# Two rows instead of four between the softmax units of tile 1, four instead of six between the sample's, scaling on ScalarE, and the sample's routing on both partition halves

## The diff under test

In tile 1, VectorE no longer scales the probabilities by gate over sum: it writes the four factors, and ScalarE multiplies (`p_scale`). The two `yield`s between the factors and the next unit's maxima and after them become none, so that a unit has two rows instead of four. The sample is treated alike (`s_scale`), with four rows per unit instead of six. In the second norm, one row stands between the mean square and the reciprocal, and two between the second and third column section. The sample's 8 heads are routed as 4 heads on each partition half in one part instead of two, so that the scores for heads 4 to 7 are written to partitions 64 to 127, and the copies that spread the result over the halves (`sample_experts`) are gone.

```diff
-        N_PARTS, FIRST_PART = [4, 4, 2], [0, 4, 8]
+        N_PARTS, FIRST_PART, N_HEADS = [4, 4, 1], [0, 4, 8], [PH, PH, HH]
@@ ScalarE
+            def p_scale(u):
+                act.wait_ge(s_pg, N_PG + u - 7)
+                for k in range(4):
+                    v = Pp[:, u % 2, k // 2, (k % 2) * 256:(k % 2 + 1) * 256]
+                    last = A(v, v, copy, scale=sm[:, u % 2, k:k + 1])
+                last.then_inc(s_pn, 1)
             p_exp(8)
             for u in range(8, 16):
                 t, gp, r = UNITS[u]
+                p_scale(u)
                 if u < 15:
                     p_exp(u + 1)
                 act.wait_ge(s_T, u + 1)
...
+            def s_scale(b):
+                act.wait_ge(s_pg, N_PG + 8 + b + 1)
+                for k, (lo, hi) in enumerate(SPANS):
+                    v = Ps[:, b % 2, lo:hi]
+                    last = A(v, v, copy, scale=sm[:, b % 2, k:k + 1])
+                last.then_inc(q_pn, 1)
...
                 if b + 1 < DB:
                     kt_out(b + 1)
+                s_scale(b)
+                if b + 1 < DB:
                     s_exps(b + 1)
                 act.wait_ge(q_T, b + 1)
...
                 A(QPT_12[:, 2 * i:2 * i + 2, 0:192], src, copy).then_inc(s_qA, 1)
-                A(QPT_12[:, 2 * i:2 * i + 2, 192:256], src[:, :, 128:192], copy).then_inc(s_qA, 1)
@@ TensorE
-            for k in range(8):
-                pe.wait_ge(s_qA, 4 + min(4 * k + 4, 16))
+            for k in range(4):
+                pe.wait_ge(s_qA, 4 + min(2 * k + 2, 8))
...
+            for k in range(4, 6):
+                for i in range(4):
+                    for half in range(2):
+                        hp = 8 * half + 4 * (k - 4) + i
+                        last = mm(PS[64 * half:64 * half + 64, k, i * 128:(i + 1) * 128], QPT_12[:, hp, 128:192], skT[:, hp % 2 * PH + hp // 2, :],
+                                  start=True, stop=True, tile_position=(0, 64 * half))
+                last.then_inc(s_scp, 1)
@@ VectorE, p_norm
+                if t == 1:
+                    V.tensor_tensor(s4, s4, gate, ALU.mult).then_inc(s_pg, 1)
+                    return
                 link(V.tensor_tensor(s4, s4, gate, ALU.mult))
                 for k in range(4):
-                    v = (Pp if t else Pp0)[:, u % 2, k // 2, (k % 2) * nk:(k % 2 + 1) * nk]
+                    v = Pp0[:, u % 2, k // 2, (k % 2) * nk:(k % 2 + 1) * nk]
                     last = V.tensor_scalar(v, v, sm[:, u % 2, k:k + 1], None, ALU.mult)
@@ VectorE, smp_norm
-                link(last)
-                for k, (lo, hi) in enumerate(SPANS):
-                    last = V.tensor_scalar(Ps[:, b % 2, lo:hi], Ps[:, b % 2, lo:hi], sm[:, b % 2, k:k + 1], None, ALU.mult)
-                last.then_inc(q_pn, 1)
+                last.then_inc(s_pg, 1)
@@ VectorE, beside_dots
                     p_norm(u)
                     if u < 15:
-                        yield
                         p_max(u + 1)
-                    yield
@@ VectorE, beside_sums
                     smp_norm(b)
                     if b + 1 < DB:
-                        yield from pause(2)
+                        yield
                         s_max(b + 1)
-                    yield from pause(2)
+                    yield
...
-                rms2(1)
                 yield
+                dve.wait_ge(s_sq2, 6)
+                V.tensor_scalar(sumsq[:, 1:3], sumsq[:, 1:3], 1.0 / D, EPS, ALU.mult, ALU.add).then_inc(s_ms2, 1)
+                yield
+                dve.wait_ge(s_rt2, 2)
+                link(V.reciprocal(rstd[:, 1:3], rstd[:, 1:3]))
                 for n in range(4):
                     modulate2(n)
+                    if n == 1:
+                        yield
+                        yield
@@ VectorE, beside_sums1
-                for half in range(2):
-                    yield from paced(experts(2, half), 2)
+                yield from paced(experts(2, 0), 2)
                 yield from pause(2)
                 shares(2)
-                sample_experts()
```

More of the change, by code:

```diff
@@ L179, in build @@
         dots = view(early_at + 768, TILES, 128)
-        eid_s = view(early_at + 1152, 64).bitcast(I32)
-        gw_s = view(early_at + 1216, 64)
+        eid_s = eid[:, 2].rearrange("p a b -> p (a b)")[:, 0:64]
+        gw_s = gw[:, 2].rearrange("p a b -> p (a b)")[:, 0:64]
         idxs = view(early_at + 1280, 2, 8).bitcast(I32)
@@ L314, in build @@
         s_S, s_mx, s_exp, s_pn = sem("scores"), sem("row_max"), sem("exps"), sem("probs")
+        s_pg, N_PG = s_kc1, 1
         s_T, s_TA, s_o, s_oc = sem("probs_T_psum"), sem("probs_T"), sem("out_psum"), sem("out_ready")
@@ L824, in expert_exp @@
                 for part in range(N_PARTS[t]):
-                    n = PH // N_PARTS[t]
+                    n = N_HEADS[t] // N_PARTS[t]
                     w = gw[:, t, part * n:(part + 1) * n]
@@ L946, in _ @@
                 A(QPT_12[:, 2 * i:2 * i + 2, 0:192], src, copy).then_inc(s_qA, 1)
-                A(QPT_12[:, 2 * i:2 * i + 2, 192:256], src[:, :, 128:192], copy).then_inc(s_qA, 1)
             sc12 = scratch_of(1)["sc"]
-            for k in range(8):
+            for k in range(6):
                 act.wait_ge(s_scp, 4 + k + 1)
@@ L1488, in _ @@
                 last.then_inc(s_free, 1)
-            for k in range(8):
-                pe.wait_ge(s_qA, 4 + min(4 * k + 4, 16))
+            for k in range(4):
+                pe.wait_ge(s_qA, 4 + min(2 * k + 2, 8))
                 for i in range(4):
-                    hp = 4 * (k % 4) + i
-                    last = mm(PS[:, k, i * 128:(i + 1) * 128], QPT_12[:, hp, k // 4 * 128:(k // 4 + 1) * 128], skT[:, hp % 2 * PH + hp // 2, :], start=True, stop=True)
+                    hp = 4 * k + i
+                    last = mm(PS[:, k, i * 128:(i + 1) * 128], QPT_12[:, hp, 0:128], skT[:, hp % 2 * PH + hp // 2, :], start=True, stop=True)
                 last.then_inc(s_scp, 1)
-            pe.wait_ge(s_sc, 4 + 8)
+            for k in range(4, 6):
[5 more added lines that the diff above has]
+                last.then_inc(s_scp, 1)
+            pe.wait_ge(s_sc, 4 + 6)
             ada(5, 0, NK)
@@ L1799, in experts @@
                 else:
-                    dve.wait_ge(s_sc, 4 + 4 * (t - 1) + (part + 1) * 4 // N_PARTS[t])
+                    dve.wait_ge(s_sc, 4 + part + 1 if t == 1 else 4 + 6)
                 yield from top16([sc[:, 2 * n * part + i, :] for i in range(2 * n)], val1, idx1, 2 * n)
@@ L1822, in experts @@
                 link(V.scalar_tensor_tensor(out=eid[:, t, heads], in0=picked[:, 0], scalar=float(PK), in1=picked[:, 1], op0=ALU.mult, op1=ALU.add))
-                if t < 2:
-                    dve.sem_inc(s_eid, 1)
+                dve.sem_inc(s_eid, 1)
             def shares(t):
-                w, total = gw[:, t], stat[:, 16:16 + PH]
+                n = N_HEADS[t]
+                w, total = gw[:, t, 0:n], stat[:, 16:16 + n]
                 dve.wait_ge(s_e2x, FIRST_PART[t] + N_PARTS[t])
@@ L1831, in shares @@
                 link(V.reciprocal(total, total))
[L1832 to L1840, removed]
+                link(V.tensor_tensor(w, w, total.unsqueeze(2).to_broadcast([128, n, TOPK]), ALU.mult))
             for n in range(4):
```

## The program it belongs to

```python
def masked_softmax(s, mask, axis):
    s = jnp.where(mask, s, NEG)
    e = jnp.where(mask, jnp.exp(s - jnp.max(s, axis=axis, keepdims=True)), 0.0)
    return e / jnp.maximum(jnp.sum(e, axis=axis, keepdims=True), 1e-30)
...
    out = g[..., 0:1] * o_c + g[..., 1:2] * o_s + g[..., 2:3] * o_w   # three branches, gated
...
x1 = x + mod[:, 2] * mix_out(o_nsa, o_pool, w_out)
h2 = modulate(x1, mod[:, 3], mod[:, 4], g_norm2)
y = x1 + mod[:, 5] * peer(h2, ...)
...
def peer(...):                            # per block of 128 tokens; 8 heads, 16 experts each
        q = (xb @ peer_wq).reshape(PEER_TBLOCK, PEER_HEADS, 2, PEER_QDIM // 2)
        s = jnp.einsum('thpd,phkd->thpk', q, peer_subkeys)       # 128 keys per half
        s1, i1 = lax.top_k(s[:, :, 0], PEER_TOPK)
        s2, i2 = lax.top_k(s[:, :, 1], PEER_TOPK)
        ...                               # top 16 of the 256 sums: eid, and their softmax g
        a = jax.nn.gelu(jnp.einsum('td,thkd->thk', xb, peer_u[eid]), approximate=False)
        return jnp.einsum('thk,thkd->td', (g * a), peer_v[eid])
```

## Baseline

| | before |
|---|---|
| median of 3 runs | 2422.94 us (2418.38 to 2430.64) |
| profiled execution | 2424.53 us, its span 2422.7 us |
| busy: VectorE, TensorE, GpSimd, ScalarE | 1763.9, 1263.3, 1204.8, 220.4 us |
| DMA moved | 942.59 MB, mean 389 GB/s |
| row dots and sums inline on VectorE (lines 2019, 2045) | 580.8 us in 256, 526.5 us in 224 |
| DMA in GB/s, slices 14 to 25 of 40 (60.6 us each) | 352 412 411 401 391 418 335 417 421 362 362 366 |
| DMA in GB/s, slices 26 to 39 | 422 422 422 407 422 405 417 419 415 422 422 422 422 310 |

### Its profile

The page is one execution under the profiler, slowest core; times in us unless marked ns, Lnnn a source line. Parts: engine busy times, 40 slices in busy tenths (PEclk is TensorE's granted clock), DMA queues, the critical chain, the costliest instruction groups (busy, mean ns, idle before and its releaser), DMA issues.

```text
span 2422.7 us, 18764 instructions
## 1 busy us (share of the span) xinstructions
PE 1263.3 (52%) x6785; PEld 699.1 (29%) x6785; DVE 1763.9 (73%) x2297; ACT 220.4 (9%) x584; POOL 1204.8 (50%) x686
## 2 busy tenths in 40 slices
PE   6699979998934561768989630000045555100001
PEld 3443434662413441653439400000012222000000
DVE  1020012398579998986675699999999997999998
ACT  3110023100011331210010110000000000000000
POOL 1000000022267654763333347788876666788884
PEclk9899999999975675558969865555567767555555
DMA  9979999899999999999989999999999999999997
GB/s 319 372 310 422 402 392 225 312 390 422 423 401 374 403 352 412 411 401 391 418 335 417 421 362 362 366 422 422 422 407 422 405 417 419 415 422 422 422 422 310
DMA packets 156919, 942.59 MB, mean 389 GB/s; under 512 B 18075, under 2 KB 32099, under 8 KB 52942
## 3 DMA queue, kind: packets, MB, share of 16 engines
q0 software_dynamic: 94784, 682.66, 69.1%
q1 hardware_dynamic: 62047, 258.78, 28.9%
HBM read 935.39 MB, written 10.26 MB: 390 GB/s over the span
## 4 chain that ended last, share of the span: by engine, by line
DMA 26%; DVE 26%; PE 23%; POOL 16%; issue 7%; SPq 1%; ACT 1%; DVEq 0%; POOLq 0%
POOL arena L676 14%; DMA arena<-in_peer_v,arena 11%; DMA arena<-in_peer_u,arena 8%; DVE arena L2019 8%; DVE arena L2078 6%; PE PS L1464 4%; DMA arena<-in_w_ada 4%; DVE arena L2045 3%; POOL arena L688 3%; PE PS L1509 3%; PE PS L990 2%; PE PS L1190 2%; PE PS L1098 2%; PE PS L1044 1%; DVE arena L1776 1%
## 5 line engine op out<-in xcount | busy, mean ns | idle before, releaser
L676 POOL DMA_INDIRECT arena<-in_peer_u,arena x256 | 479.7, 1874 | 364.7 <-DVE arena L2019 221.8
L2019 DVE CUSTOM_DVE_ANT_0 arena<-arena 128x2048 f32<-128x2048 f32 x256 | 580.8, 2288 | 77.0 <-DMA arena<-in_peer_u,arena 75.0
L2045 DVE SCALAR_TENSOR_TENSOR arena<-arena 128x2048 f32<-128x2048 f32 x224 | 526.5, 2350 | 123.1 <-DMA arena<-in_peer_v,arena 118.2
L676 POOL DMA_INDIRECT arena<-in_peer_v,arena x256 | 427.2, 1669 | 352.4 <-DVE arena L2045 215.7
L1509 PE MATMUL PS<-arena 128*128 128x512 f32 x240 | 171.3, 880 | 471.1 <-DMA arena<-in_peer_v,arena 471.1
L1509 PEld LDWEIGHTS PS<-arena 128*128 128x128 f32 x240 | 65.9, 288 | 576.9 <-issue 576.9
L1515 PE MATMUL PS<-arena 128*64 128x512 f32 x8 | 6.5, 983 | 341.2 <-DVEq L2088 341.2
L990 PE MATMUL PS<-arena 128*32 128x512 f32 x768 | 118.1, 712 | 77.1 <-DMA arena<-in_w_ada 73.9
L2078 DVE SCALAR_TENSOR_TENSOR arena<-arena 128x2048 f32<-128x2048 f32 x64 | 150.5, 2352 | 4.6 <-DVE arena L2068 0.6
L2075 DVE CUSTOM_DVE_ANT_0 arena<-arena 128x2048 f32<-128x2048 f32 x64 | 145.2, 2291 | 8.8 <-DMA arena<-in_peer_u,arena 7.0
L688 POOL DMA_INDIRECT arena<-in_peer_v,arena x64 | 139.4, 2178 | 19.5 <-issue 19.2
(11 more groups left out here) (350 smaller groups left out, 1933.2 us busy)
## 6 DMA issues: line engine op xcount, KB each, us to landing
arena<-in_w_ada SPq DMA_DIRECT2D x96, 1024.0 KB, 14.1
arena<-in_w_in SPq DMA_DIRECT2D x32, 1048.0 KB, 11.3
arena<-in_peer_wq SPq DMA_DIRECT2D x32, 1024.0 KB, 13.3
arena<-in_w_in SPq DMA_DIRECT2D x32, 768.0 KB, 11.6
arena<-in_w_out SPq DMA_DIRECT2D x24, 1024.0 KB, 27.7
arena<-in_w_out SPq DMA_DIRECT2D x16, 512.0 KB, 26.4
arena<-in_peer_u,arena POOLq DMA_INDIRECT x320, 13.9
arena<-in_peer_v,arena POOLq DMA_INDIRECT x320, 13.6
```

The source lines that it names most:

```text
L676: pool.indirect_dma_start(out=rows_ring[:, k % NROW, :], out_offset=None, in_=tables[kind], in_offset=bass.IndirectOffsetOnAxis(ap=ids[:, ...
L2019: V.tensor_tensor_reduce(out=buf, in0=buf, in1=h2(t), scale=1.0, scalar=0.0, op0=ALU.mult, op1=ALU.add, accum_out=dots[:, t, r:r + 1]).the ...
L2045: V.scalar_tensor_tensor(out=acc[t], in0=rows_ring[:, k % NROW, :], scalar=dots[:, t, r:r + 1], in1=acc[t], op0=ALU.mult, op1=ALU.add).the ...
```

## Timing with the edit

The edit cost 2.1% of the run time.

The change takes 2475.43 us (2470.11 to 2480.68) against 2425.16 us: a ratio of 1.0209, with a 95% interval of 1.0173 to 1.0244. It is slower, by 50 us; 24 were forecast, and the time lies 3 us above the range.

What follows compares the result with a forecast made beforehand. The prediction took DMA near 422 GB/s as the bound, with loss only where VectorE uses rows slower. Losses of 20 and 15 us, less gains of about 7 and 4, gave +24 us: 2447 us, between 2422 and 2472.

Steps and rivals of the forecast that it cites:

- What bounds the kernel: From tile 1's first softmax unit on, DMA near 422 GB/s sets the time; only stretches where VectorE uses rows slower lose.
- Tile 1's units: Tile 1's eight softmax units: a ScalarE and TensorE chain of about 9.6 us each, 16 rows less, 20 us lost.
- The sample's units: The sample's softmax units: fifteen rows fewer need 37 us less, TensorE's own work allows perhaps 20; 15 us lost.
- The norm's hole: Second norm: a hole of 11.6 us of DMA, of which three rows placed into its waits should fill about 7.
- The sample's routing in one pass: Sample's routing: a single pass saves VectorE time where DMA is almost full, about 4 us gained.
- The way to the other side: Both unit chains: TensorE's clock rises with denser work, so they keep up with VectorE; 2405 us, faster by over 0.5%: 0.19.

## Afterwards

### Why the prediction was right in direction and wrong in size

The main cause is the number of rows between the softmax steps: with fewer of them, VectorE waits for the scores and exponentials of the next step instead of using rows, and DMA stands idle. With the row counts of the kernel before put back and everything else as changed, the time is 2398.25 us instead of 2475.43, below the 2425.16 of the kernel before; with the lower row counts alone in the kernel before it is 2470.97. Beside the old row counts the rest of the change gains about 25 us; beside the lower ones it gains nothing.

Two steps of the forecast's sum failed: the loss at the sample's units was put at 15 us and was 25, and tile 1's routing, which had no term at all, lost 16. The other terms came out smaller than forecast. The forecast added 20 + 15 - 7 - 4 = 24 us; the holes in DMA grew by 12 (tile 1's units), 25 (the sample's), 16 (tile 1's routing), and shrank by 2 at the norm and 2 in the rest: 49.

- **What bounds the kernel: right.** The forecast took DMA at 422 GB/s as the clock and holes in it as the only cost. Added up over 10 us windows, the holes grew by 49.0 us, the span by 50.0. The Trainium skill, Perfetto Trace Analysis, section Roofline, puts the 16 DMA engines of a core at about 435 GB/s together; the trace stops 2 to 3% short of that, at 422 to 424.
- **Tile 1's units: mechanism right, size too large.** The forecast had a chain of 9.6 us through ScalarE and TensorE per unit, against 6.5 us of VectorE, and 20 us lost. The unit took 10.1 us and VectorE waited 18.7 us in all, but the first two units, 6.3 us each, did not yet wait, and the hole grew by 12 us. The forecast also counted 16 rows less; the diff takes out 15, since the last unit has no next one behind it. The wait needs both parts: fewer rows alone made the hole 3 us larger, ScalarE's scaling alone 10 us smaller. With four rows and ScalarE scaling a unit took 10.7 us and DMA was full; the chain of 10 us hides behind such a unit, and not behind one of two rows. The four scalings took 1.70 us, where an exponential's 0.5 us each had been assumed. The Trainium skill, ScalarE: Activation LUTs, section What ACT_TABLE_LOAD costs, gives 186 ns + 0.833 ns per element, 93 ns per pointer operand and 93 ns of overlap: 0.40 us for each of these by an estimate from that page, and the trace agrees (4 x 0.40 + 0.09 = 1.69).
- **The sample's units: a failed step, in its size.** The forecast went by TensorE's busy time, 14.90 of 20 us, and let the eight units become 20 us shorter, so that fifteen rows of 37 us would leave some 15 lost. From the first unit's maxima to the last's they became 10 us shorter, and the hole grew by 25 us. Busy time was the wrong measure. The unit is a ring over three engines: maxima 1.3 us, exponentials and copies 2.5, output matmuls 7.1, key transposes 2.0, copies 1.1, scores 2.8, which with the hand-overs make the 17.0 us of the change. With six rows a unit had taken 17.3 us on average, so hardly any time was there to be saved. With VectorE scaling the ring is 17.0 us as well: the scalings run beside TensorE's matmuls and do not lengthen it.
- **What the forecast left out: tile 1's routing.** It had no term for it, and it cost 16 us. The work beside the rows is placed by counting rows: the softmax of the sample had 15 rows less, so the routing, set 44 rows after the norm, moved against the weight loads. Before, it began when the row loop had ended, at 1396 us, and TensorE used the last eight of sixteen weight loads beside it, up to 1416 us. In the change it began at 1426 us, eight of VectorE's rows before the loop's end; only three weight loads were left, the last used at 1441 us. The next gathers need the indices that the routing writes, and came only at 1465 us; from 1455 to 1465 us DMA moved nothing (0 GB/s), and the 20 us from 1450 on hold a hole of 16 us. Twelve rows less in front of the routing gave 17 us back (2458.1 us), and the sample's rows put back shrank this hole from 41.1 us to 19.2.
- **The norm's hole: a gain that fewer rows hid.** Three rows in its waits were to give 7 us. In the change the hole went only from 13.4 to 11.6 us. Between kernels with the same row counts the gain is there: 16.6 to 11.6 with the lower counts, 15.0 to 5.1 with the old ones. Why the hole is wider with fewer rows ahead of it was not traced.
- **The sample's routing in one pass: small, and not shown by itself.** 4 us were forecast; the holes after 1640 us went from 6.8 to 4.2, and no run has this part alone.
- **The way to the other side did not come.** It needed TensorE's clock to rise with denser work. The granted clock in the sample's units stayed at 0.50 of full speed, the 1.2 GHz level, in all 20 us windows from 980 to 1100 us but one (0.59). In tile 1's units it was 0.67 to 0.76 in the windows from 820 to 880 us, where it had been 0.59 to 0.80 before. Where it did come higher, 0.83 and 0.91 from 820 to 860 us with fewer rows alone, VectorE did not wait for the chain, and yet the hole was 3 us larger than before: two rows of 2.5 us of DMA do not fill a unit of 7.7 us.

The direction and the mechanism stood; the sum failed on a bound taken from busy time and on a stage, 300 us later, whose place in the row count the change moved. That the time came within 3 us of the range is partly luck: the term for tile 1's units was 8 us too large.

### What to carry to other kernels

Where DMA is the limit, add up the shortfall from its ceiling by stage: here the differences of such sums gave the differences in span of eight profiles to within 5 us, and they show stages that a change moves without touching them. Work that runs beside a row loop needs enough rows per step to cover its own chain over all engines; take that chain from start to start of a step in the timeline, over several steps, not from an engine's busy time. When side work is placed by a count of rows, taking rows out at one place moves everything behind it against the transfers, so the counts behind it have to be set anew.

### What the runs showed that was not expected

- Moving the sample's scaling from VectorE to ScalarE left its unit's length where it was: 17.0 us either way, both with four rows.
- Long waits of VectorE can cost nothing: in the change it waited 9.8 and 13.4 us for the two halves of the output projection, while DMA stood at 418 GB/s from 1160 to 1180 us and at 420 and 422 from 1200 to 1240 with weights and rows.
- The releaser "issue" was put on the largest new wait, 35.0 us in six; what released it, the end of the scores 0.16 us before, stands only in the timeline.
